# Tokens as the streamed side of every f32 matmul: 64 standing weight columns per column half in place of standing tokens

### What does this kernel compute?

```python
D_MODEL = 1024; SEQ = 512; CHUNK = 64; D_FF = 2816; BRANCH_W = 512; MEM_LEN = 256

def hybrid_mixer(h, w_in, sinks, lb, hg_norm_g, w_branch, w_out, cos, sin):
    parts = jnp.split(h @ w_in, np.cumsum(IN_SIZES)[:-1].tolist(), axis=-1)   # 7424 columns
    rq, rk, rv, rg, sq, sk, sv, hq, hf, hi, ho, gates = parts
    y_a = retention(rq, rk, rv, rg, cos, sin)          # head_rms(y) * silu(g)
    y_b = swa_with_sinks(sq, sk, sv, sinks, cos, sin)
    y_c = hgrn2(hq, hf, hi, ho, lb, hg_norm_g)         # rms over 512, * norm_g, * silu(og)
    ys = jnp.stack([y_a, y_b, y_c], axis=2)
    yb = jnp.einsum('bsnc,ncd->bsnd', ys, w_branch)
    g = jax.nn.sigmoid(gates.reshape(B, S, N_BRANCH, D_MODEL))
    return jnp.sum(g * yb, axis=2) @ w_out

def conv_ffn(h, w_up, conv_w, conv_b, w_down):
    z = h @ w_up                                       # 1024 x 5632
    zp = jnp.pad(z, ((0, 0), (CONV_W - 1, 0), (0, 0)))
    zc = conv_b
    for j in range(CONV_W):                            # CONV_W = 3
        zc = zc + zp[:, j:j + S] * conv_w[j]
    a, u = jnp.split(zc, 2, axis=-1)
    return (jax.nn.silu(a) * u) @ w_down               # 2816 x 1024

def reference(x, mem, positions, ...):
    h = rms_norm(x, norm_mix_g);  x = x + hybrid_mixer(h, ...)
    h = rms_norm(x, norm_mem_g);  x = x + mem_xattn(h, rms_norm(mem, mem_norm_g), w_mq, w_mkv, w_mo)
    h = rms_norm(x, norm_ffn_g);  x = x + conv_ffn(h, w_up, conv_w, conv_b, w_down)
    return rms_norm(x, final_norm_g)
```

### What was edited?

All f32 products now have the weights standing and the tokens streaming. `standing` goes over the same slots; each of its matmuls takes 64 columns of weights on one column half and streams the 66 tokens, so that the product has channels on partitions. For a pair of slots (1024 x 512) the loop makes 8 x 4 x 2 matmuls. `rq` leaves the split products. The down product keeps its form, tokens standing.

What had tokens on partitions is laid out anew: the turns of `hq`, `rq`, `sq`, `ya`, `yc`, `mix`, `x1`, `mq`, `x2` and of each up group are gone; x stays with channels on partitions until the end, where eight matmuls with the identity add x2 into the bank of the down product. Rotations use a product with a permutation (`swapped`). The sums of squares over channels are formed by adds on VectorE and one matmul with ones (`summed`), and the factors of the norms are multiplied into the operand ahead of its product (`hT`, `x1T`, `x2T`), where before they were applied to the rows behind it. The matmuls of `ha0` to `ha3`, which stood between the own and near halves of the gate groups, now stand between groups. The four 1 MB halves of the two buffers of split weights serve as slots of raw weights from `hob` on and not only from `vi0` and `wb10`.

```diff
-MORE_AT = {"vi0": (RAWS + 4, RAWS + 5), "wb10": (RAWS + 6, RAWS + 7), "mva": (RAWS, RAWS + 1),
+MORE_AT = {"hob": (RAWS + 6, RAWS + 7, RAWS + 4, RAWS + 5), "mva": (RAWS, RAWS + 1),
            "u0b": (RAWS + 2, RAWS + 3)}
 MORE_RAWS = 8
-ONCE = range(RAWS + 4, RAWS + 8)
-OTHER_USE = {"mk0": "vi1", "mk1": "wb11"}
+PAIRED = (RAWS + 6, RAWS + 4, RAWS + 7, RAWS + 5)
+LAST_PAIRED = "g5b"
 WR = 2
-SPLITTED = {M_OF[n] for n in ("rk", "hf0", "hf1", "skv", "rq", "mk0", "mk1", "mva", "mvb")}
+SW = 64
+SPLITTED = {M_OF[n] for n in ("rk", "hf0", "hf1", "skv", "mk0", "mk1", "mva", "mvb")}
...
+                if SPLIT[n] == "hob":
+                    sp.wait_ge(split_used, M_OF["hf1"] + 1)
+                if SPLIT[n] == "g0b":
+                    sp.wait_ge(split_used, M_OF["skv"] + 1)
...
-            def tokens(slots, name, xh, xl, width):
+            def standing(slots, name, x, blocks=4, halves_of=None):
                 claim(name)
-                tiles = SLOT // width
-                for slot in slots:
-                    ready(slot)
-                    vH, vL = weights(slot, width)
+                tiles = SLOT // (P * blocks)
+                for i, slot in enumerate(slots):
+                    pe.wait_ge(*landed(M_OF[slot]))
+                    v = raw[RAW[M_OF[slot]][0]][:, :].rearrange("p (k c) -> p k c", k=tiles)
                     for k in range(tiles):
-                        last = three(bank(name, T, 0, width), xh[:, k, 0:T], xl[:, k, 0:T], vH[:, k, :], vL[:, k, :],
-                                     k == 0, k == tiles - 1)
+                        kk = tiles * i + k
+                        if halves_of and kk % 4 == 0:
+                            pe.wait_ge(*halves_of[kk // 4])
+                        for a in range(blocks):
+                            for s in range(P // SW):
+                                c = P * a + SW * s
+                                last = pe.matmul(ps[SW * s:SW * s + SW, G[name].bank, T * a:T * a + T],
+                                                 v[:, k, c:c + SW], x(kk), start=kk == 0 and a == 0,
+                                                 stop=kk == tiles * len(slots) - 1, skip_group_check=True)
                     last.then_inc(split_used, 1)
-            def parts(x):
-                return x[:, :, HALO:T], x[:, :, 0:HALO]
-            def own_of(slot, name, xo, i, n, halves_of=None):
...
-                        pe.matmul(own, xo[:, kk, :], v[:, k, OB * s:OB * s + OB], start=kk == 0,
-                                  stop=kk == n - 1, skip_group_check=True)
-            def near_of(slot, name, xn, i, n):
...
-                        last = pe.matmul(near, xn[:, kk, :], v[:, k, QB * j:QB * j + QB], start=False,
-                                         stop=kk == n - 1, skip_group_check=True)
-                last.then_inc(split_used, 1)
...
+            def of(x):
+                return lambda kk: x[:, kk, :]
+            def h_of(kk):
+                return hT[:, :, kk, :]
+            def summed(name, src, n):
                 claim(name)
...
+                end(pe.matmul(bank(name, P, 0, n), zero[:, 1:2].to_broadcast([P, P]), src, start=True, stop=True), name)
+            def swapped(name, src, n):
+                claim(name)
+                end(pe.matmul(bank(name, P, 0, n), cst[:, K_PERM:K_PERM + P], src, start=True, stop=True), name)
...
-            tokens(["rq"], "rq", hH, hL, 256)
-            pe.wait_ge(EV["h_own"], 1)
-            tiled_pair((["hqa", "hqb"], "hq"), (["sqa", "sqb"], "sq"), (h_own, h_near))
-            pe.wait_ge(EV["rq_rope"], 1)
-            turn("rqT", [rqr[:, P * i:P * i + P] for i in range(2)])
+                swapped(f"rs{e}", rkc[:, e, :], W)
+            pe.wait_ge(EV["h_T"], 1)
+            standing(["rq"], "rq", h_of, 2)
+            standing(["hqa", "hqb"], "hq", h_of)
+            pe.wait_ge(*read("rq"))
+            swapped("rqP", rqc[:, :, :], 2 * T)
+            standing(["sqa", "sqb"], "sq", h_of)
             pe.wait_ge(EV["sk_rope"], 2)
             turn("skT", [skr[:, 0, :], skr[0:SWA_KEYS - P, 1, :]])
-            tiled(["rga", "rgb"], "rg", (h_own, h_near))
-            pe.wait_ge(EV["sq_rope"], 1)
-            turned("sqT", sqr)
-            pe.wait_ge(*read("hq"))
-            turned("hqT", hqs)
-            tiled(["hoa", "hob"], "ho", (h_own, h_near))
-            pe.wait_ge(*read("rqT"))
+            standing(["rga", "rgb"], "rg", h_of)
+            pe.wait_ge(*read("sq"))
+            swapped("sqP", sqc[:, :, :], HT)
+            standing(["hoa", "hob"], "ho", h_of)
...
+            standing(["g1a", "g1b"], "g1", h_of)
+            standing(["g2a", "g2b"], "g2", h_of)
+            pe.wait_ge(EV["khat"], 1)
+            pe.wait_ge(EV["hg_keys"], 1)
+            pe.wait_ge(EV["hg_q"], 1)
+            ha(0, range(H))
+            standing(["g3a", "g3b"], "g3", h_of)
...
-                    for h in (0, 2, 1, 3):
-                        o = T * (RET_ORDER.index(h) if kind == "r" else h)
-                        own = ps[OWN * (h // 2):OWN * (h // 2) + OWN, G[name].bank, P * (h % 2):P * (h % 2) + P]
-                        pe.matmul(own, src[:, k, o + HALO:o + T], value(kind, k, h), start=k == 0 and h % 2 == 0,
-                                  stop=k == KD - 1, skip_group_check=True)
-                for k in range(KD):
                     for h in range(H):
                         o = T * (RET_ORDER.index(h) if kind == "r" else h)
-                        near = ps[QT * h:QT * h + HALO, G[name].bank, OB:BW]
-                        last = pe.matmul(near, src[:, k, o:o + HALO], value(kind, k, h), start=False, stop=k == KD - 1,
-                                         skip_group_check=True)
+                        for s in range(P // SW):
+                            last = pe.matmul(ps[SW * s:SW * s + SW, G[name].bank, T * h:T * h + T],
+                                             value(kind, k, h)[:, SW * s:SW * s + SW], src[:, k, o:o + T],
+                                             start=k == 0 and h == 0, stop=k == KD - 1, skip_group_check=True)
...
+            pe.wait_ge(EV["yr_sq"], 1)
+            summed("rsum", ysq[:, :, :], HT)
...
+            pe.wait_ge(EV["x1_T"], 1)
+            standing(["mqa", "mqb"], "mq", of(x1T))
...
+            claim("dn")
+            for kk in range(KD):
+                if kk % 4 == 0:
+                    pe.wait_ge(*read(f"wm{kk // 4}"))
+                e, s, j = kk // 4, kk // 2 % 2, kk % 2
+                pe.matmul(ps[OWN * s:OWN * s + OWN, G["dn"].bank, OB * e + P * j:OB * e + P * j + P],
+                          x2[:, kk, HALO:T], ident, start=e == 0 and j == 0, stop=False, skip_group_check=True)
+            pe.wait_ge(EV["x2_ss"], 1)
+            summed("fold_2", x2q[:, 0, :], T)
...
+            pe.wait_ge(EV["x2_T"], 1)
             for c in range(CH):
-                if c == 0:
...
+                standing([f"u{c}a", f"u{c}b"], f"u{c}", of(x2T))
...
+            for s in range(2):
+                c = slice(T // 2 * s, T // 2 * s + T // 2)
+                tt(hT[:, s, :, :], hH[:, :, c].bitcast(F32), hL[:, :, c].bitcast(F32), ALU.add)
+            dve.wait_ge(*q.last)
+            for s in range(2):
+                c = slice(T // 2 * s, T // 2 * s + T // 2)
+                tt(hT[:, s, :, :], hT[:, s, :, :], rrow[:, c].unsqueeze(1).to_broadcast([P, KD, T // 2]), ALU.mult,
+                   "h_T" if s else None)
...
+            def square_sums(name, src, squares, g, dst):
+                for n in (2, 1):
+                    for e in range(2):
+                        if n == 2:
+                            dve.wait_ge(EV[f"{name}_sq"], e + 1)
+                        tt(squares[:, 4 * e:4 * e + n, :], squares[:, 4 * e:4 * e + n, :],
+                           squares[:, 4 * e + n:4 * e + 2 * n, :], ALU.add)
+                    dve.wait_ge(*q.last)
+                tt(squares[:, 0, :], squares[:, 0, :], squares[:, 4, :], ALU.add, f"{name}_ss")
+                tt(dst[:, :, :], src[:, :, :], spread(par[:, g:g + KD], KD, T), ALU.mult)
+            def normed(fold, dst, to):
+                dve.wait_ge(*read(fold))
+                inverse(x_r[:, :], x_r[:, :])
+                dve.wait_ge(*q.last)
+                if to == "x2_T":
+                    tt(x_r[:, 0:HALO], x_r[:, 0:HALO], core[:, O_VALID:O_VALID + HALO], ALU.mult)
+                    dve.wait_ge(*q.last)
+                tt(dst[:, :, :], dst[:, :, :], x_r[:, :].unsqueeze(1).to_broadcast([P, KD, T]), ALU.mult, to)
+            def added(name, dst, other):
+                for e in range(2):
+                    n, c = f"{name}{e}", slice(4 * e, 4 * e + 4)
+                    lo(ROOM[n])
+                    dve.wait_ge(*made(n))
+                    tt(dst[:, c, :], bank(n, P, 0, HT).rearrange("p (a t) -> p a t", a=4), other[:, c, :], ALU.add, n)
+            dve.wait_ge(EV["xres_in"], 16)
+            added("wo", x1, xres)
```

(204 more changed lines are left out.)

329 lines of the change are left out of this document (92 added, 237 removed).

### What did one profiled run look like?

The page is one execution under the profiler, slowest core; times in us unless marked ns, Lnnn a source line. Parts: engine busy times, 40 slices in busy tenths (PEclk is TensorE's granted clock), DMA queues, the critical chain, the costliest instruction groups (busy, mean ns, idle before and its releaser), DMA issues.

```text
span 322.4 us, 8792 instructions; the slowest of 8 cores (319.8 to 322.4 us)
## 1 busy us (share of the span) xinstructions
PE 312.8 (97%) x3912; PEld 237.1 (74%) x3912; DVE 139.0 (43%) x377; ACT 117.6 (36%) x255; POOL 3.3 (1%) x11
## 2 busy tenths in 40 slices
PE   8799999999999999999999999999999999999993
PEld 3588898677777777999876979778667667575731
DVE  0763899959753530022149534315100440505062
ACT  1745886031318342300363312324121550504262
POOL 0010000000020000000000000000000000000000
PEclk9999999999999999999999999999999999999998
DMA  6999999559999995999604999999994999999921
GB/s 152 343 306 314 338 340 336 206 180 296 322 345 339 354 343 184 300 313 358 246 10 137 319 309 341 336 336 353 358 292 175 301 319 353 341 349 337 344 102 35
DMA packets 16482, 91.55 MB, mean 284 GB/s; under 512 B 1853, under 2 KB 4797, under 8 KB 6461
## 3 DMA queue, kind: packets, MB, share of 16 engines
q1 hardware_dynamic: 15997, 90.33, 82.9%
q10 hardware_dynamic: 448, 0.66, 0.8%
HBM read 90.72 MB, written 0.26 MB: 282 GB/s over the span
## 4 chain that ended last, share of the span: by engine, by line
PE 93%; DMA 2%; DVE 1%; ACT 1%; issue 0%; DVEq 0%; ACTq 0%
PE ps L739 31%; PE ps L749 16%; PE ps L666 9%; PE ps L667 9%; PE ps L668 9%; PE ps L1074 5%; DMA raw<-ws 2%; PE ps L960 2%; PE ps L791 2%; PE ps L892 1%; PE ps L966 1%; PE ps L782 1%; PE ps L897 1%; PE ps L793 1%; PE ps L868 1%; PE ps L1050 1%
## 5 line engine op out<-in xcount | busy, mean ns | idle before, releaser
L1366 DVE SCALAR_TENSOR_TENSOR cv<-ps,par,cv 128x64 f32<-128x64 f32 x88 | 18.9, 277 | 51.0 <-ACT cv L1125 50.4
L739 PE MATMUL ps<-raw,x2T 128*64 128x256 f32 x352 | 39.6, 380 | 0.0
L739 PE MATMUL ps<-raw,h_own 128*64 128x256 f32 x320 | 36.5, 382 | 0.0
L739 PEld LDWEIGHTS ps<-raw,x2T 128*64 128x64 f32 x352 | 24.9, 137 | 13.9 <-issue 2.4
L739 PEld LDWEIGHTS ps<-raw,h_own 128*64 128x64 f32 x320 | 22.2, 137 | 11.1 <-issue 0.5
L1125 ACT ACT_TABLE_LOAD x14 | 18.0, 1283 | 14.9 <-PE ps L749 13.0
L666 PE MATMUL ps<-hH,wH 128*128 128x512 f32 x48 | 19.0, 397 | 2.6 <-DVE hL L1366 2.6
L1141 ACT ACTIVATE wH<-raw 128x2048 fp32r<-128x2048 f32 x7 | 13.4, 1909 | 22.1 <-DMA raw<-ws 13.5
L749 PE MATMUL ps<-raw,x2T 128*2 128x128 f32 x704 | 20.7, 272 | 0.0
L1074 PE MATMUL ps<-raw,act 128*64 128x512 f32 x88 | 20.2, 599 | 0.2 <-DVE act L1359 0.2
L1385 DVE TENSOR_TENSOR wL<-raw,wH 128x2048 fp32r<-128x2048 f32 x7 | 16.0, 2286 | 9.2 <-ACT wH L1141 9.2
(11 more groups left out here) (302 smaller groups left out, 556.6 us busy)
## 6 DMA issues: line engine op xcount, KB each, us to landing
raw<-ws SPq DMA_DIRECT2D x76, 1024.0 KB, 15.1
xtok<-xw SPq DMA_DIRECT2D x1, 2048.0 KB, 20.8
vr<-ws SPq DMA_DIRECT2D x2, 1024.0 KB, 9.1
xg<-xT SPq DMA_DIRECT2D x3, 512.0 KB, 11.3
raw<-ws SPq DMA_DIRECT2D x4, 256.0 KB, 8.9
raw<-ws SPq DMA_DIRECT2D x2, 512.0 KB, 11.9
memT<-memT SPq DMA_DIRECT2D x1, 1024.0 KB, 6.1
decay<-decay SPq DMA_DIRECT2D x1, 528.0 KB, 11.8
```

What stands on the lines that cost most here:

```text
L739: pe.matmul(own, xo[:, kk, :], v[:, k, OB * s:OB * s + OB], start=kk == 0, stop=kk == n - 1, skip_group_check=True)
L1366: emit(dve.scalar_tensor_tensor(o, a, s, b, op0, op1), to)
```

### How fast was the old version?

| | before |
|---|---|
| median of 3 runs | 323.01 us (322.97 to 323.68) |
| span of the profiled execution, slowest core | 322.4 us (cores 319.8 to 322.4) |
| PE busy | 312.8 us (97%), 3912 matmuls |
| PEld (weight loads) busy | 237.1 us (74%), 3912 |
| DVE busy, ACT busy | 139.0 us (43%), 117.6 us (36%) |
| HBM read | 90.72 MB, 282 GB/s over the span |
| chain that ended last | PE 93%; DMA 2%; DVE 1%; ACT 1% |
| matmul lines in that chain | L739 (own) 31%, L749 (near) 16%, L666 to L668 9% each, L1074 (down) 5% |

### Did it help?

Run time went up by 5.1%.

| | before | changed |
|---|---|---|
| median | 323.52 us (5 runs) | 341.51 us (336.78 to 342.97, 5 runs) |
| ratio to before | | 1.051 (95%: 1.043 to 1.059) |
| the same, in another session | 323.53 us | 335.13 us, ratio 1.036 (1.030 to 1.041) |
| profiled execution, slowest core | 322.4 us | 339.7 us (cores 322.4 to 339.7) |
| PE busy, matmuls | 312.8 us, 3912 | 286.9 us, 4760 |

What follows compares the result with a forecast made beforehand. It took TensorE to fall from 322 to about 272 us, plus some 4 us, leaving transfers as bound: some 270 us, 4 us start, 8 us tail and about 4 us with full slots, near 286 us, range 275 to 302.

Steps and rivals of the forecast that it cites:

- TensorE's own speed: Standing products: 30 to 33 ns an instruction, about 4.1 us a pair; TensorE saves 39 us plus 11 us of turns.
- about 10 us of its gain: Mostly in the FFN: the part of TensorE's gain given back as waits for weights, once transfers bound the kernel.
- the sum: Whole kernel: transfers some 270 us, 4 us start, 8 us tail, about 4 us with all slots full, near 286 us.
- 4 us for times when all slots are full: Weight transfers: about 4 us added to the transfer time for times when all slots are full.
- The price of a pair of slots: Standing products: 128 instructions at 30 to 33 ns, about 4.1 us a pair, if column halves load side by side.
- The strongest rival: Standing products: column halves load in turn, 59 ns an instruction, 7.6 us a pair, about 370 us; one chance in eight.
- 39 us less of products: TensorE: some 30 pair-equivalents, each 1.3 us cheaper, save 39 us.
- 11 us less of turns: TensorE: turns, about 0.65 us for each group before, save 11 us.
- Some 270 us of transfers: Load queues: 90 MB in the main queue take 267 us, unchanged, some 270 us with the rest.
- the new bound: Whole kernel: transfers, with start, tail and times of full slots, set the time near 286 us.
- 4 us for the norm of x2: Before the first up group: the norm of x2 must now end first, adding some 4 us on TensorE's side.

### Why was the prediction wrong?

It said 286 us, 275 to 302 us, faster; the kernel took 341.5 us in one measurement and 335.1 us in another, against 323.5 us. What it took from TensorE's own speed was right. The step that failed is that TensorE, so much faster, would run on until the transfers of the weights set the pace, so that only about 10 us of its gain would go back, as waits for weights. Two other waits took that gain back, and with the lower clock behind them more than it, and the sum had both at nothing: 29 to 40 us for instructions, and 9.3 to 12.5 us for one late load.

**The main cause: TensorE outran the fetch of its own instructions.** The new form has as many as 128 pairs of weight load and matmul in 3.95 us, and it then often stopped, mostly for 1 to 3 us, 29 to 40 us in the chain. With half the instructions of these products and all the loads the waits fell to 2.5 to 3.9 us and the kernel to 306.6 us; with all instructions and no wait for a slot they stayed (34 to 39 us, 335.4 us); with the loads also cut they fell to 8 to 12 us and the kernel to 302.7 us (297.0 and 308.4). So, as an estimate from these times, the waits are worth about 30 us, and they need both the many instructions and the busy DMA engines. The instructions come in blocks of about 128 pairs, over the DMA engines that the weights keep full, and, as an estimate from waits 6.3 to 6.8 us apart in the FFN, such a block then takes 6 to 7 us to come. The form before used 96 pairs in 5.26 us in the FFN and in 5.46 us elsewhere, that is 7.0 to 7.3 us for 128, just slow enough. A pair of slots in that form, in the query and gate groups (L739 the own tokens, L749 the near ones):

```profile
68.74 3.60 PE ps L739 x32
72.35 1.86 PE ps L749 x64
```

By the Trainium skill ("Runtime: NRT & Kernel Launch", Instruction fetch mechanics) instructions are fetched in blocks of 16 KiB, 256 of them, and the cost at a boundary is mostly hidden. The traces agree on the block (16 KB, about 260 instructions) and not on the cost, in most cases 1 to 3 us where it shows, while the DMA engines are full.

**The second cause: one load came to stand behind a slot that was not free.** Without it the kernel would have been no slower than before, and no faster either. The buffers of the split weights now circulate with the other slots. By the placement rule of the kernel, `wo1a`, a slot of the second output product, used to take a buffer that the last gate group had freed; now it takes that of `wb11`, a slot of a branch product, which is free only once that product has run. All loads stand in one queue in order, and the memory tokens stand behind `wo1a`: they were issued at 161.6 to 173.7 us where they had gone at 152.3 to 154.9 us. ScalarE waits for them ahead of the root that the third branch needs, TensorE for their sums of squares. TensorE stood still for 9.3 to 12.5 us on each core, and ran on at half clock for a while. With nothing but this load and the small residual behind it put one slot earlier, the time of the branch stage, from the value products to the memory's keys, shrank from 35 to 23.7 us. Side by side in one session the ratio to the kernel before was 1.036 with the late load and 1.002 with the early one, 11 us; in sessions of their own it was 1.051 and 1.005. The prediction allowed 4 us for times when all slots are full and never asked what now stood behind which slot.

**The steps one by one.**
- The price of a pair of slots, 4.1 us if loads of the two column halves run side by side: right, 3.88 to 3.95 us, 31 ns an instruction against the 59 ns that they would take one after the other. The Trainium skill ("TensorEngine Tiling (Array Packing)", Key Properties) says that different tiles can load and multiply in parallel; the trace agrees, as 64 instructions on one half alone took the same 3.88 us as 128 on both.
- The strongest rival, loads one after the other and 370 us: wrong in its mechanism. The kernel did become slower, as it said, but from causes that it did not name.
- 39 us less of products and 11 us less of turns on TensorE: the work did shrink, its busy time from 312.8 to 286.9 us (278.8 us in the second measurement), and the pair even took less than was summed. In the stage of the query and gate groups, though, 68.2 us became 75 us, while it took 60.3 us with half the instructions as well as with the loads cut. The fetch cost some 15 us there alone, twice the 8 us that the new form saves in that stage.
- Some 270 us of transfers, and with what comes before and behind them 286 us, as the new bound: the transfers took what was said, 78.8% of 339.7 us, 268 us, in the main queue, but the bound was not reached, because that queue stood idle for 72 us instead of 55 us before. Where the instructions were halved, the loads did set the end of the FFN, but at 306.6 us, with the stop for the memory tokens still in it.
- 4 us for the norm of x2 ahead of the up groups: about right, on core 2 5.6 us from the last add of x2 at 244.4 us to the first up product at 250.0 us, 1.8 us of it an instruction wait.

**The clock.** The mean granted clock was 0.996 before and 0.865 to 0.942 after. At the stop it went to 0.50, which is 1.2 GHz, while TensorE was idle, and the third branch's 128 instructions behind it took 4.8 to 6.4 us on the eight cores, where they took 3.96 us at full clock with the load early. The shorter instruction waits let it fall too: on core 0 it was 0.69 from 64 to 68 us, behind a stretch of 4 us with 2.07 us busy. That is a price of the waits. The clock of about 0.81 is something else, and its cause is open. It held on cores 2 and 3 of one execution from about 50 to 206 us and had set in by 52 us, ahead of the first wait of this kind; in the second measurement it held on cores 2 to 5 from about 250 us on. From the first up product to the end those four took 92.1 to 93.3 us and the other four 87.7 to 92.4 us. In the first measurement the one execution of five with no core's mean clock under 0.92 took 336.8 us, against a median of 341.5 us. The kernel that waited for no slot had no long stretch of it and took 335.4 us. So some 5 us may be its price, by estimate; no run separates it.

Not tried: the early load together with fewer instructions. How much below 306 us that would come is open.

### What carries over to other kernels?

Count instructions as well as matmul time. A form that needs more, shorter ones can be faster in the array and still lose where the DMA engines are full; here 128 pairs in 4 us were too many and 128 in 7 us were not, and the sign was an "issue" wait at a constant count of instructions, not at the ends of buffers. And when a change gives an in-order load queue more buffers or another rotation, list for every load what the slot in front of it waits for: a small load that heads a long dependence should go ahead of any slot that can be held.

### What did the runs show of the hardware?

- Weight loads on the two column halves run side by side: 128 pairs with 64 standing and 66 streamed f32 columns took 3.88 to 3.95 us, and 64 such pairs on one half took 3.88 us.
- TensorE's instructions came in packets of about 16 KB or 260 instructions. With the DMA engines full, 128 pairs in 3.95 us often ended in a wait of up to 3 us; with few loads under way, 511 pairs ran in 16.67 us without one.
- In the changed kernel a granted clock of about 0.81 held on cores 2 and 3 for some 150 us from about 50 us on, and in another session on cores 2 to 5 from about 250 us on; the mean clock of the kernel before was 0.995 to 0.997 on every core. What set it off is open.
